# Head scaling and transpose copies of the key tiles and the first query group: from VectorE to ScalarE

### What is the reference?

```python
def rms_norm(x, g):
    y = xf * lax.rsqrt(jnp.mean(xf * xf, axis=-1, keepdims=True) + EPS)
    return y * g

z = h @ w_in                                             # 2048 -> 13312 columns
q_a = rms_norm(q_a.reshape(b, L, 16, 128), q_norm)       # root mean square per head
k_a = rms_norm(k_a.reshape(b, L, 4, 128), k_norm)
if latent:
    q_use = rope_2d(q_a)
    k_all = concatenate([ctx_k, rope_2d(k_a)], axis=1)
    v_all = concatenate([ctx_v, v_a], axis=1)
else:
    q_use, k_all, v_all = q_a, k_a, v_a                  # k_a, v_a are outputs as well
o_a = block_attention(q_use, k_all, v_all)
```

### What does the change do?

For the keys (`role == "k"`) and query group 0 (`role == 0`) two steps go to another engine. The multiplication by the head roots, one VectorE instruction of 128x512 with a broadcast operand, becomes four ScalarE activations of 128x128, each with one column of roots as its per-partition scale. The copy of 128x1024 behind the transposes, from PSUM into `kT` or `qT`, becomes a ScalarE copy. The 24 tiles and 12 copies so moved have semaphores of their own or use the bank's ScalarE counter; who waits for them is changed to match. The second product of the context key tiles, in float32 for the output, stays on VectorE, and so does all work of query groups 1 to 3.

```diff
     def proj_gen(pair, tiles, role, banks, pre=0, mods=(), step=4):
+        def z_bank():
+            return P.pool(banks, 0, 1) if role in ("k", 0) else P.pool(banks)
...
-                z_trans(scaled[0], scaled[1], P.pool(banks))
+                z_trans(scaled[0], scaled[1], z_bank())
...
+def tiles_scaled(eng, S, n):
+    eng.wait_ge(S.zsc_act, min(n, 24))
+    if n > 24:
+        eng.wait_ge(S.zsc, n - 24)
+
+def heads_copied(pe, S, u, role):
+    if role in ("k", 0):
+        pe.wait_ge(S.adone[u.b], u.adone)
+    else:
+        pe.wait_ge(S.vdone[u.b], u.vdone)
...
     # TensorE
     def ztrans(i, t, u, role):
-        pe.wait_ge(S.zsc, i + 2)
+        tiles_scaled(pe, S, i + 2)
         bank_free(u)
...
     # ScalarE
     def zrstd(p):
         act.wait_ge(S.zsum, 2 * p + 2)
         if p >= 2:
-            act.wait_ge(S.zsc, 2 * p - 2)
+            tiles_scaled(act, S, 2 * p - 2)
...
+    def zscale(i, t, role):
+        if role in ("k", 0):
+            p = i // 2
+            act.wait_ge(S.zrs, 2 * p + 2)
+            act.wait_ge(S.zsum, i + 1)
+            if p >= 2:
+                r = P.ztr[p - 2]
+                act.wait_ge(S.full[r.b], r.full)
+            for g in range(4):
+                c = (i % 2) * 4 + g
+                ins = A(T.qb[i % 4][:, g * 128:(g + 1) * 128], T.ut[i % 4][:, g * 128:(g + 1) * 128], AF.Identity, scale=T.rst[:, p % 2, c:c + 1])
+            ins.then_inc(S.zsc_act, 1)
+
+    def ztrans(i, t, u, role):
+        if role in ("k", 0):
+            bank_full(u)
+            if role == 0:
+                for s in range(4):
+                    act.wait_ge(S.nv_out[s], 16)
+            dst = T.kT if role == "k" else T.qT[0]
+            nc.scalar.copy(out=dst[:, :, t * 128:(t + 2) * 128], in_=tp(u).rearrange("p (g t) -> p g t", g=4)).then_inc(S.adone[u.b], 1)
...
     # VectorE
     def zfront(i, t, u, role):
...
         if i >= 4:
-            dve.wait_ge(S.zsc, i - 3)
+            tiles_scaled(dve, S, i - 3)
...
     def zscale(i, t, role):
         p = i // 2
+        if role == 0 or role == "k" and t < 8:
+            return
         dve.wait_ge(S.zrs, 2 * p + 2)
         dve.wait_ge(S.zsum, i + 1)
+        if role == "k":
+            dve.wait_ge(S.zsc_act, i + 1)
+            TT(u3, u3, rv, ALU.mult).then_inc(S.kraw, 1)
+            return
...
         TT(T.qb[i % 4][:].rearrange("p (g d) -> p g d", g=4), u3, rv, ALU.mult).then_inc(S.zsc, 1)
-        if role == "k" and t >= 8:
-            dve.wait_ge(S.zsc, i + 1)
-            TT(u3, u3, rv, ALU.mult).then_inc(S.kraw, 1)
 
     def ztrans(i, t, u, role):
-        bank_full(u)
-        dst = T.kT if role == "k" else T.qT[role % 2]
-        if role == 0:
-            for s in range(4):
-                dve.wait_ge(S.nv_out[s], 16)
+        if role in ("k", 0):
+            return
+        bank_full(u)
+        dst = T.qT[role % 2]
         CP(dst[:, :, t * 128:(t + 2) * 128], tp(u).rearrange("p (g t) -> p g t", g=4)).then_inc(S.vdone[u.b], 1)
```

More of the change, by code:

```diff
@@ L295, in proj_gen @@
         yield 1.0
-        z_trans(ready[0], ready[1], P.pool(banks))
+        z_trans(ready[0], ready[1], z_bank())
         yield 0.45
@@ L1019, in score @@
         if kind == "S":
-            ku = P.kuse[kt // 2] if kt < 12 else P.ckuse[kt - 12]
-            pe.wait_ge(S.vdone[ku.b], ku.vdone)
+            if kt < 12:
+                heads_copied(pe, S, P.kuse[kt // 2], "k")
+            else:
+                pe.wait_ge(S.vdone[P.ckuse[kt - 12].b], P.ckuse[kt - 12].vdone)
             for j in (2 * qi, 2 * qi + 1):
-                qu = P.quse[g][j]
-                pe.wait_ge(S.vdone[qu.b], qu.vdone)
+                heads_copied(pe, S, P.quse[g][j], g)
             mm(pbk[u.b][:], lhsT=T.kT[:, g, kt * 128:(kt + 1) * 128], rhs=qt[:, hl, qi * 512:(qi + 1) * 512],
@@ L1029, in score @@
                 kk = 8 + 2 * s + kt
-                ku, qu = P.kuse[kk // 2], P.quse[g][4 + s]
-                pe.wait_ge(S.vdone[ku.b], ku.vdone)
-                pe.wait_ge(S.vdone[qu.b], qu.vdone)
+                heads_copied(pe, S, P.kuse[kk // 2], "k")
+                heads_copied(pe, S, P.quse[g][4 + s], g)
                 ins = mm(pbk[u.b][:, s * 256:(s + 1) * 256], lhsT=T.kT[:, g, kk * 128:(kk + 1) * 128],
@@ L1476, in ylast @@
         A(T.x1[:, t, 1024:2048], T.x1[:, t, 1024:2048], AF.Identity, scale=T.nw4[:, 2 * 1:3]).then_inc(S.yv_act, 1)
-    does = dict(setup=setup, xnorm=xnorm, xtrans=xtrans, modulate=modulate, modulate_p=modulate_p, zfront=zfront, zrstd=zrstd,
+    does = dict(setup=setup, xnorm=xnorm, xtrans=xtrans, modulate=modulate, modulate_p=modulate_p, zfront=zfront, zrstd=zrstd, zscale=zscale, ztrans=ztrans,
                 vtile=vtile, exp=exp, decay=decay, rvout=rvout, ret0=ret0, rk=rk, rq=rq, kz=kz, rg=rg, state0=state0, lstep=lstep,
@@ L1625, in zscale @@
         p = i // 2
+        if role == 0 or role == "k" and t < 8:
+            return
         dve.wait_ge(S.zrs, 2 * p + 2)
         dve.wait_ge(S.zsum, i + 1)
+        rv = T.rst[:, p % 2, (i % 2) * 4:(i % 2) * 4 + 4].unsqueeze(2).to_broadcast([128, 4, 128])
+        u3 = T.ut[i % 4][:].rearrange("p (g d) -> p g d", g=4)
+        if role == "k":
+            dve.wait_ge(S.zsc_act, i + 1)
+            TT(u3, u3, rv, ALU.mult).then_inc(S.kraw, 1)
+            return
         if p >= 2:
@@ L1630, in zscale @@
             dve.wait_ge(S.full[r.b], r.full)
-        rv = T.rst[:, p % 2, (i % 2) * 4:(i % 2) * 4 + 4].unsqueeze(2).to_broadcast([128, 4, 128])
-        u3 = T.ut[i % 4][:].rearrange("p (g d) -> p g d", g=4)
         TT(T.qb[i % 4][:].rearrange("p (g d) -> p g d", g=4), u3, rv, ALU.mult).then_inc(S.zsc, 1)
-        if role == "k" and t >= 8:
-            dve.wait_ge(S.zsc, i + 1)
-            TT(u3, u3, rv, ALU.mult).then_inc(S.kraw, 1)
     def ztrans(i, t, u, role):
+        if role in ("k", 0):
+            return
         bank_full(u)
-        dst = T.kT if role == "k" else T.qT[role % 2]
-        if role == 0:
-            for s in range(4):
-                dve.wait_ge(S.nv_out[s], 16)
+        dst = T.qT[role % 2]
         CP(dst[:, :, t * 128:(t + 2) * 128], tp(u).rearrange("p (g t) -> p g t", g=4)).then_inc(S.vdone[u.b], 1)
@@ L1992, in ret0 @@
     def ret0(last):
-        sp.wait_ge(S.zsc, P.nzall)
+        tiles_scaled(sp, S, P.nzall)
         for s in range(4):
@@ L2319, in build @@
         S.tab_in, S.tab, S.ones, S.vstep = sem("rope_in"), sem("rope_tab"), sem("ones"), sem("dve_step")
-        S.zsum, S.zrs, S.zsc, S.kraw = sem("z_sum"), sem("z_rstd"), sem("z_scaled"), sem("k_out_ready")
+        S.zsum, S.zrs, S.zsc, S.zsc_act, S.kraw = sem("z_sum"), sem("z_rstd"), sem("z_scaled"), sem("z_scaled_act"), sem("k_out_ready")
         S.nk_out, S.nv_out, S.ck, S.cv = sems("nk_out", 4), sems("nv_out", 4), sem("ck_in"), sems("cv_in", 4)
```

### What did one profiled run look like?

One profiled execution on the slowest core, in us unless ns is written; L12 is line 12 of the kernel. 1 busy time (PEld: TensorE's weight loads), 2 busy tenths in 40 slices (PEclk: granted clock), 3 DMA queues, 4 the chain that ended last, 5 costly groups with the idle time before them and its releaser, 6 DMA issues.

```text
span 3556.4 us, 51564 instructions; the slowest of 8 cores (3521.7 to 3556.4 us)
## 1 busy us (share of the span) xinstructions
PE 3337.0 (94%) x19356; PEld 1719.1 (48%) x19697; DVE 1088.1 (31%) x2727; ACT 723.0 (20%) x1454; POOL 182.2 (5%) x346
## 2 busy tenths in 40 slices
PE   2599899989999998999999999999999999999998
PEld 2244566755665553444444444444444444444443
DVE  1255455226566653111111353110121011210113
ACT  3223566632222220000000132100010000000001
POOL 0000000000000000000000000000000000000000
PEclk9888999999999999999999999999999999999999
DMA  9852555435532348533322948998899998999975
GB/s 206 166 103 53 105 109 97 78 62 104 114 64 53 68 99 169 128 61 64 62 57 57 242 185 178 197 170 153 153 170 206 171 167 143 160 219 173 170 142 131
DMA packets 86802, 462.89 MB, mean 130 GB/s; under 512 B 11232, under 2 KB 28576, under 8 KB 35232
## 3 DMA queue, kind: packets, MB, share of 16 engines
q0 software_dynamic: 51168, 348.15, 57.0%
q1 hardware_dynamic: 35392, 111.43, 9.2%
HBM read 759.66 MB, written 48.01 MB: 227 GB/s over the span
## 4 chain that ended last, share of the span: by engine, by line
PE 86%; DMA 9%; DVE 2%; issue 2%; ACT 1%; DVEq 0%; SPq 0%; POOL 0%; ACTq 0%; POOLq 0%
PE pbk L1216 25%; PE pbk L1076 17%; PE pbk L1238 12%; PE pbk L1170 9%; PE pbk L993 6%; PE pbk L1068 4%; PE pbk L1195 4%; PE pbk L1051 2%; DMA sb_xsl<-x 2%; DMA sb_wsl<-w_mod 2%; PE pbk L1025 2%; DMA sb_wsl<-w_g 1%; DMA sb_wsl<-w_in 1%; DMA sb_wsl<-w_out 1%; PE pbk L1248 1%
## 5 line engine op out<-in xcount | busy, mean ns | idle before, releaser
L1216 PE MATMUL pbk<-sb_hT,sb_wsl 128*128 128x512 bf16 x4139 | 908.0, 379 | 6.8 <-DMA sb_wsl<-w_g 2.3
L1076 PE MATMUL pbk<-sb_hT,sb_wsl 128*128 128x512 bf16 x2998 | 678.6, 381 | 17.5 <-DVE sb_orS L1500 6.5
L1216 PEld LDWEIGHTS pbk<-sb_hT,sb_wsl 128*128 128x128 bf16 x4224 | 413.1, 98 | 500.4 <-issue 3.0
L1076 PEld LDWEIGHTS pbk<-sb_hT,sb_wsl 128*128 128x128 bf16 x3072 | 300.8, 98 | 363.2 <-issue 21.8
L1238 PE MATMUL pbk<-sb_wsl,sb_hid 128*128 128x512 bf16 x1897 | 416.3, 379 | 2.1
L1497 DVE TENSOR_TENSOR sb_hid<-pbk,sb_su 128x512 bf16<-128x512 f32 x132 | 91.1, 691 | 776.0 <-PE pbk L1216 776.0
L993 PE MATMUL pbk<-sb_wsl,sb_hT 128*128 128x512 bf16 x1106 | 301.4, 416 | 19.8 <-DVE sb_hT L1494 9.7
L1238 PEld LDWEIGHTS pbk<-sb_wsl,sb_hid 128*128 128x128 bf16 x1936 | 189.4, 98 | 228.4
L1265 ACT ACTIVATE sb_pT<-pbk 128x512 bf16<-128x512 f32 x416 | 230.4, 598 | 126.1 <-PE pbk L1025 97.6
L1265 ACT ACTIVATE sb_su<-pbk 128x512 bf16<-128x512 f32 x132 | 78.8, 597 | 787.2 <-PE pbk L1216 787.2
L1497 DVE TENSOR_TENSOR sb_tB<-pbk,sb_bcg 128x512 f32<-128x512 f32 x96 | 65.9, 687 | 427.0 <-PE pbk L1238 362.6
(11 more groups left out here) (155 smaller groups left out, 2346.6 us busy)
## 6 DMA issues: line engine op xcount, KB each, us to landing
sb_wsl<-w_g POOLq DMA_DIRECT2D x66, 1024.0 KB, 21.3
sb_wsl<-w_u POOLq DMA_DIRECT2D x66, 1024.0 KB, 21.0
sb_wsl<-w_d POOLq DMA_DIRECT2D x60, 1024.0 KB, 9.2
sb_wsl<-w_in POOLq DMA_DIRECT2D x57, 1024.0 KB, 9.8
sb_wsl<-w_mod POOLq DMA_DIRECT2D x48, 1024.0 KB, 10.8
sb_x<-x SPq DMA_DIRECT2D x12, 1024.0 KB, 6.9
x1s<-sb_x SPq DMA_DIRECT2D x12, 1024.0 KB, 4.8
sb_x<-x1s SPq DMA_DIRECT2D x12, 1024.0 KB, 36.9
```

Source lines behind the costliest of these rows:

```text
L1076: ins = mm(pbk[u.b][:], lhsT=wv(ld, 16, 256)[:, k, c0:c0 + 128], rhs=hT[:, k, b * 512:(b + 1) * 512], start=k == 0, stop=k == 15)
L1216: ins = mm(pbk[u.b][:], lhsT=wv(ld, 16, 256)[:, k, e * 128:(e + 1) * 128], rhs=hT[:, k, b * 512:(b + 1) * 512], start=k == 0, stop=k == 15)
```

### How long did it take before?

| | |
|---|---|
| measured runs of the kernel, us | 4182.34, 4159.23, 3555.99 (median 4159.23) |
| profiled execution, own time | 3557.62 us |
| its span on the slowest core (core 2) | 3556.4 us |
| spans of the eight cores | 3521.7 to 3556.4 us |
| busy, share of the span: TensorE, its weight load | 94%, 48% |
| busy: VectorE, ScalarE, GpSimd | 31%, 20%, 5% |
| chain that ended last, share of the span | TensorE 86%, DMA 9%, VectorE 2%, issue 2%, ScalarE 1% |
| mean granted clock of core 2 | 0.980 |

### What was predicted before the run?

TensorE was taken to set the pace; 2 to 3 us at 170 to 180 us plus 2 to 4 at the attention's start, less about 1, gave +3 to +6 on 3557.6, hence 3562 us, range 3545 to 3580.

### Faster or slower?

Run time stayed within half a per cent, up by 0.32%.

| | before | after |
|---|---|---|
| median of 21 runs each, us | 3555.45 | 3568.03 |
| ratio after to before | | 1.0032, 95% interval 1.0016 to 1.0048 |
| profiled execution, own time, us | 3557.62 | 3556.59 |
| span of the slowest core, us | 3556.4 (core 2) | 3555.2 (core 7) |
| busy VectorE, ScalarE on core 2, us | 1088, 723 | 1066, 763 |

The change makes the kernel slower by 0.32%, 11.4 us of 3555.45 (5.7 to 17.1 us). The medians count every execution; a ratio leaves out those in which one die ran at a lower granted clock, and the mean core span that is used further down leaves out every die with a core that was granted less than 0.984 of the clock. The profiled execution after the change is the second shortest of 21, so its own time says nothing about the difference.

What follows compares the result with a forecast made beforehand.

Steps and rivals of the forecast that it cites:

- The work moved: Keys and query group 0: 24 products and 12 copies take 24.7 us off VectorE; ScalarE takes on 49.7 us.
- TensorE sets the pace, and projections of other tiles cover the longer way of a pair: Mid-stage, TensorE is busy 19.82 of 20 us; roots to transposes growing from 1.37 to 3.14 us is covered as a rule.
- 2 to 3 us more at 170 to 180 us: ScalarE is busy 7.11 of 10 us there and TensorE has gaps, one of 2.03 us before the first transposes.
- A relieved VectorE gives back about 1 us: Set against the losses: VectorE, with less work, may give back about 1 us.
- 2 to 4 us at the start of the attention: The last pair's scaling and copy, 4.15 us, stand among ScalarE's exponentials while TensorE waits for banks; 2 to 4 us show.
- The sum: All terms together: +3 to +6 us on the profiled execution's 3557.6 us, hence 3562 us, or 0.1%.
- the strongest other way: ScalarE's in-order list delays squares and the release of banks at every pair; all 49.7 us show: 3607 us, 1.4% more.

### Why was the prediction wrong?

The cause of the loss is the scaling by the head roots on ScalarE, and mostly that of query group 0. Three runs on one chip show it. With the scaling put back on VectorE, and the copies left on ScalarE, two executions took 3546.5 and 3550.2 us against 3546.9 us before, and the mean core span (from first to last instruction, averaged over the cores) was 1.0 us above before. With the copies put back and the scaling left it was 9.8 us above, and with the keys put back and group 0 left 10.5 us.

**The work moved: VectorE's share right, ScalarE's too high, and neither decides.** The prediction took 24.7 us off VectorE and put 49.7 us on ScalarE. The pages show 21.9 us less and 39.9 us more. The scaling came out cheaper than forecast, since activations of 0.388 us that follow each other overlap: eight take 2.44 us, not 3.14.

**TensorE sets the pace, and projections of other tiles cover the longer way of a pair: this is the step that failed.** It was read from the slowest core of the profiled execution, core 2, which was granted 0.81 of the clock there and needed 9.2 us for a pair of projections:

```profile
291.54 0.70 PE L1003 MATMUL pbk<-sb_identb,sb_qb 128*128 128x128 bf16 x8
...
300.73 0.70 PE L1003 MATMUL pbk<-sb_identb,sb_qb 128*128 128x128 bf16 x8
```

Cores 2 and 3 ran so; the other six were granted 0.99 or 1.00 in that stretch. On core 7, at full clock, TensorE's own work for a pair takes 7.6 us:

```profile
283.74 0.61 PE L1003 MATMUL pbk<-sb_identb,sb_qb 128*128 128x128 bf16 x8
...
284.41 7.07 PE L993 MATMUL pbk<-sb_wsl,sb_hT 128*128 128x512 bf16 x32
291.38 0.61 PE L1003 MATMUL pbk<-sb_identb,sb_qb 128*128 128x128 bf16 x8
```

A loop ran beside it, once per pair of tiles: ScalarE's reciprocal roots, the scaling, VectorE's products and sum of the next tile, ScalarE's square and VectorE's products and sum of the one after, and the roots again. Before the change a turn of it took 8.32 us, more than TensorE's 7.6. From the transposes of the second pair of group 0 to those of the fourth TensorE took 16.64 us (274.74 to 291.38 us, the first projections slower behind a wait), and two turns of the loop are 16.64 us as well: the loop had no slack left, so what was added to it showed. The other cores bear this out. The shortest way from roots to transposes is 2.3 us. For the fourth pair it was 2.3 to 2.5 us on five of the six cores at full clock, so they had at most 0.2 us to spare (the sixth, 3.4), and 4.0 and 4.9 us on the two slower cores, which had 1.7 us and more. The core that the prediction read was one of the two that could hide the change. The prediction saw that ScalarE was idle most of the time (busy 3.90 of 20 us) and did not ask what it was waiting for: it waited for VectorE's sum of the tile before. In such a loop the two engines' idle time is the time in which the other works, and none of it is room.

The move added 1.88 us to each turn. Scaling took VectorE 1.2 us of the loop, during which ScalarE squared the next tile. On ScalarE it takes 2.35 us, and the square has to follow. On core 7 the products of the next tile began 1.82 us after the roots before and 3.70 us after, and the period went from 8.32 to 10.20 us. From the roots of the second pair of group 0 to the first scores the median core took 34.1 us instead of 28.2, four cores 33.2 or 33.3 us and four 34.9 us. Two longer turns are 3.8 us; the longer way from roots to transposes is 1.1 us (2.27 us before, 3.41 after on core 7). Together they are the 5 us of the first four cores. The other four lost 1.7 us more, since they were granted 0.58 to 0.64 of the clock over 4 us behind TensorE's new wait of some 2.6 us for the scaling: 32 matmuls took 8.76 us there on core 7, and 7.07 us on core 0, which kept the full clock behind the same wait.

That ScalarE can do most of group 0's work at almost no cost, in another order, is shown by a run of its own: with the keys and the last pair back on VectorE, and ScalarE's two squares set ahead of the scaling and the copy, ScalarE still scaled ten of the twelve tiles and made all copies of group 0, and the kernel took 1.4 us more than before (ratio 1.0004, 0.9994 to 1.0015). With the keys back alone, and neither reordering nor the last pair's return, it was 13.5 us more than before (8.9 to 18.1). How much of that the reordering alone is worth in time isn't settled. In mean core span the two runs differ by 8.1 us (10.5 and 2.3 above before, on two chips), and the last pair's return was worth 4.6 us where it alone was changed; the 3.5 us or so that are left are an estimate of it. But with both reorderings alone on the kernel after the change, 3.3 us left the loop's stretch, and the time was still 13.9 us above before (8.9 to 19.2), the mean core span 10.7. So the loop's part is shown in the traces' stretches, and its price in time is in part argued.

**2 to 3 us more at 170 to 180 us: the keys did cost about that (3.3 us), but at another place and by another wait.** The wait before the first transposes was 1.81 us against 1.20 on core 7, and 1.9 against 1.7 in the median of the cores. What the keys cost came later: from TensorE's last wait for the keys' weights, at about 166 us, to the roots of the second pair of group 0 the median core lost 3.3 us, and with the keys put back these were gone (106.0 us against 105.9 before and 109.2 after). ScalarE's longer list delayed the transposes of the input tiles: near 200 us TensorE waited 3.55 us instead of 1.64 for a cast of ScalarE, before and then after on core 7, and 3.2 to 3.6 us instead of 0.8 to 1.7 on all cores:

```profile
202.93 1.05 PE L973 MATMUL pbk<-sb_identb,sb_xnp 128*128 128x128 bf16 x16 [1.64 <-ACT sb_vall L1337]
```
```profile
206.82 1.86 PE L989 MATMUL pbk<-sb_identb,sb_xnp 128*128 128x128 bf16 x16 [3.55 <-ACT sb_vall L1375]
```

**A relieved VectorE gives back about 1 us: it gave more, and kept none.** Behind the keys TensorE waited 2.62 us for VectorE's scaling before and 0.16 us after (core 7). But what follows hangs on a DMA that writes the keys out of the buffer that VectorE needs next; it was issued at 259.9 us instead of 255.3, and VectorE waited until 270.6 us instead of 265.7 for it (core 7 came 1.0 us later to the keys' last weights already, so 3.6 and 3.9 us of this are the change's). TensorE's wait behind it grew from 5.55 to 10.19 us. TensorE had caught up, and then stood longer.

**2 to 4 us at the start of the attention: right.** From the first scores to the last pair's transposes it took 7.7 us instead of 4.9. Giving that pair's scaling back to VectorE made it 5.4 and took 4.6 us off the mean core span (10.7 to 6.1 us above before). ScalarE's list there, before and then after on core 7, and the wait of TensorE for the exponentials behind it:

```profile
302.92 0.22 ACT L1265 ACTIVATE sb_rst<-sb_ssq 128x8 f32<-128x8 f32 x1
...
303.35 3.55 ACT L1265 ACTIVATE sb_pT<-pbk 128x512 bf16<-128x512 f32 x7
```
```profile
314.91 0.21 ACT L1281 ACTIVATE sb_rst<-sb_ssq 128x8 f32<-128x8 f32 x1
...
316.28 2.43 ACT L1281 ACTIVATE sb_qb<-sb_ut,sb_rst 128x128 bf16<-128x128 f32 x8
...
319.34 0.59 PE L1042 MATMUL pbk<-sb_qT,sb_kT 128*128 128x512 bf16 x1 [2.43 <-ACT sb_pT L1281]
```

**The sum.** The forecast was +3 to +6 us, 4.4 us as the time was stated; the kernel lost 11.4 us, 2.6 times that. By stretches: 3.3 us up to the roots of the second pair, 5.9 in the loop, 2.8 at the last pair, 12.0 us. The direction and the last term stand; the loop's 5.9 us were missing altogether. That the median of 3568.03 us lies inside the stated range of 3545 to 3580 us is owed to the range's width. The forecast of the strongest other way, ScalarE's list delaying the squares at every pair, named the mechanism and priced it by the whole 49.7 us instead of by the 1.88 us that a turn grows.

The Trainium skill, Perfetto Trace Analysis, Optimization Strategy, advises to find the gaps of the engine that limits within the stretch in question and what it waits for there. By that rule core 7 before the change shows TensorE waiting 5.55 us on VectorE's scaling, and no gap in the two turns behind it: there the missing slack shows only in the two equal times of 16.64 us. Its section Optimizing Scalar/DVE Operations says "if DVE is saturated, offloading some work to Scalar (or even GPSIMD) may make sense". VectorE was busy 16.00 of 20 us on that core and the offloading lost time, since both engines stood in one loop; the advice is for a saturated engine, and here neither was.

### What carries over to other kernels?

An engine that is idle three quarters of a stretch has no room if it takes turns with another engine and that loop sets the pace: read what ended its idle time, and price a move by what it adds to one turn of the loop, including what used to run beside it and now must queue. Where work is moved to another engine's in-order list, set ahead of it what the other engine waits for. Read the pace of a stretch from more than one core; the slowest core of a profile may be the one whose lower clock hides the loop.

### What was not expected of the hardware?

- Activations of 128x128 with a per-partition scale took 0.388 us each but eight in a row 2.44 us, 0.305 us apiece. The Trainium skill, Perfetto Trace Analysis, Optimizing Scalar/DVE Operations, states that profiled latency is larger than engine-busy time because the write acknowledgement overlaps with the next instruction; the trace agrees that neighbours overlap, and does not show by what.
- After its wait of 10.19 us TensorE took 8.65 us for 32 matmuls of 128x512, at a granted clock of 0.50 from 280 to 284 us, the lower of its two levels (1.2 of 2.4 GHz); before the change it took 7.93 us after its wait of 5.55 us, and 7.07 us where it had not waited. So a wait costs more than its length.
- A wait of about 2.6 us did this on some cores and not on others: of the eight cores after the change four were granted 0.58 to 0.64 of the clock over the next 4 us and took up to 8.76 us for the 32 matmuls, and four stayed at 1.00 and took 7.07 us. In the repeated run of the same kernel two of eight were slowed so.
